# A macaron transformer layer on eight cores: modulation rows issued from GpSimd's queue, x ahead of c, and hi products ahead of lo products in the first block

## The diff under test

1. The 56 row transfers go from SP's queue to GpSimd's. They keep their waits and their buffers, and stand after GpSimd's small additions of the start and ahead of its mask work. SP's queue holds only weights from slot 4 on, each with its own wait.
2. x comes in four contiguous parts of two feature blocks (512 KB), ahead of c.
3. ACT's Silu of c stands behind the eight squares; the table load for the square root stands behind the Silu. DVE waits for the Silu behind the additions of the squares.
4. The diagonal matrix is one tensor_tensor of 512 columns in place of four tensor_scalar of 128.
5. In block 0 PE runs the eight hi*hi products first, as soon as the hi parts are there, then the sixteen that need a lo part.
6. Five buffers of the post stage (`rawx`, `rawy`) shrink from 2112 to 2048 elements for each partition.

```diff
-            sp.dma_start(c_row[:, :], c_in).then_inc(c_landed, 16)
-            for k in range(KC):
-                sp.dma_start(xT[:, k, :], xt_in[:, k, :]).then_inc(x_landed[k], 16)
+            for q in range(KC // 2):
+                sp.dma_start(xT[:, 2 * q:2 * q + 2, :], xt_in[q, :, :, :]).then_inc(x_landed[q], 16)
+            sp.dma_start(c_row[:, :], c_in).then_inc(c_landed, 16)
...
-            for n in range(LEAD, LEAD + 3):
-                load(n)
-            rows(0)
-            rows(1)
-            for i in range(1, GU_IT):
-                for j in range(5):
-                    rows(5 * i - 3 + j)
-                load(2 * i + 5)
-                load(2 * i + 6)
-            for n in range(2 * GU_IT + 5, N_FFN1):
-                if n - 2 * GU_IT - 5 + 5 * GU_IT - 3 < N_ADA:
-                    rows(n - 2 * GU_IT - 5 + 5 * GU_IT - 3)
+            for n in range(LEAD, N_FFN1):
                 load(n)
...
+            for s in range(N_ADA):
+                if s >= 2:
+                    pool.wait_ge(ada_used, s - 1)
+                pool.dma_start(ada_ring[:, s % 2, :], ada_t[(2 * KC + s) * P:(2 * KC + s + 1) * P, :]).then_inc(ada_landed[s % 2], 16)
...
-            for b in range(TB):
-                ins = dve.tensor_scalar(tmpB[:, 1, b * P:(b + 1) * P], ident, first_norm[:, 1, b:b + 1], None, ALU.mult)
-            ins.then_inc(diag_ready, 1)
+            dve.tensor_tensor(tmpB[:, 1, :].rearrange("p (b q) -> p b q", b=TB), ident.unsqueeze(1).broadcast_to([P, TB, P]),
+                              first_norm[:, 1, :].unsqueeze(2).broadcast_to([P, TB, P]), ALU.mult).then_inc(diag_ready, 1)
...
+            pe.wait_ge(lead_rounded, 1)
+            pe.wait_ge(h_hi_ready, 1)
+            for n in range(LEAD):
+                if n == LEAD - 1:
+                    pe.wait_ge(rstd_copied, 1)
+                for f in range(2):
+                    pe.matmul(gate_up_bank(n, f), w(n, f * P, P)[0], h1[:, 0, 0, :], start=True, stop=False)
+            pe.wait_ge(lead_split, 1)
+            pe.wait_ge(h_ready, 1)
+            for n in range(LEAD):
+                for f in range(2):
+                    pe.matmul(gate_up_bank(n, f), w(n, f * P, P)[0], h1[:, 1, 0, :], start=False, stop=False)
+                    pe.matmul(gate_up_bank(n, f), w(n, f * P, P)[1], h1[:, 0, 0, :], start=False, stop=False)
+            for k in range(1, KC):
```

More of the change, by code:

```diff
@@ L145, in build @@
         post = ExitStack()
-        raw_x = [twice(f"rawx{s}", [P, WIDE], where=post) for s in range(3)]
+        raw_x = [twice(f"rawx{s}", [P, SLOT], where=post) for s in range(3)]
         mixed = ExitStack()
@@ L157, in build @@
         raw_v = twice("rawv", [P, SLOT], where=post)
-        raw_y = [twice(f"rawy{s}", [P, WIDE], where=post) for s in range(2)]
+        raw_y = [twice(f"rawy{s}", [P, SLOT], where=post) for s in range(2)]
         attention = ExitStack()
@@ L211, in build @@
         lead_rounded, lead_split = sem("lead_rounded"), sem("lead_split")
-        x_landed = [sem(f"x_landed{k}") for k in range(KC)]
+        x_landed = [sem(f"x_landed{q}") for q in range(KC // 2)]
         data_landed, const_landed = sem("data_landed"), sem("const_landed")
@@ L493, in std_of @@
                 act.activation(dst, var, ACT.Sqrt).then_inc(std_ready, 1)
-            act.wait_ge(c_landed, 16)
-            act.activation(c_row[:, :], c_row[:, :], ACT.Silu).then_inc(cact_ready, 1)
             act.wait_ge(data_landed, 32)
-            act.activation(first_norm[:, 1, :], ones_ident[:, 0:TB], ACT.Sqrt)
+            act.activation(first_norm[:, 1, :], ones_ident[:, 0:TB], ACT.Silu)
             for k in range(KC):
-                act.wait_ge(x_landed[k], 16)
+                act.wait_ge(x_landed[k // 2], 16)
                 if k >= 3:
@@ L503, in _ @@
                 act.activation(tmpA[:, k % 2, :] if k else tmpB[:, 0, :], xT[:, k, :], ACT.Square).then_inc(sq_ready, 1)
+            act.wait_ge(c_landed, 16)
+            act.activation(c_row[:, :], c_row[:, :], ACT.Silu).then_inc(cact_ready, 1)
+            act.activation(tail_norm[:, 1, :], ones_ident[:, 0:TB], ACT.Sqrt)
             def lead_part(k):
@@ L742, in _ @@
                 dve.tensor_tensor(tmpB[:, 0, :], tmpB[:, 0, :], tmpA[:, k % 2, :], ALU.add).then_inc(sq_used, 1)
+            dve.wait_ge(cact_ready, 1)
             pro_sum(0, 1)
@@ L1101, in gate_up, with gate_up_bank @@
                 return last
-            for k in range(KC):
+            def gate_up_bank(n, f):
+                return banks[gate_bank(n // 2) + 2 * (n % 2) + f][:, :]
+            pe.wait_ge(lead_rounded, 1)
[12 more added lines that the diff above has]
+            for k in range(1, KC):
                 pe.wait_ge(lead_split, k + 1)
@@ L1106, in _ @@
                 for n in range(LEAD):
-                    if k == 0 and n == LEAD - 1:
-                        pe.wait_ge(rstd_copied, 1)
                     last = gate_up(n, k)
@@ L1531 @@
     for core in range(NCORES):
-        xt = a["x"][order_of_tokens(core)].T.reshape(KC, P, T).transpose(1, 0, 2)
+        xt = a["x"][order_of_tokens(core)].T.reshape(KC // 2, 2, P, T).transpose(0, 2, 1, 3)
         maps.append({"xt": np.ascontiguousarray(xt), "const": constants_of(core), **shared})
```

11 lines of the change are left out of this document (2 added, 9 removed).

## The program it belongs to

```python
c_act = silu(c)
mod = c_act @ ada_w + ada_b
(sh1, sc1, gt1, sh2, sc2, gt2, sh3, sc3, gt3) = split(mod, 9)
h = rms_norm(x, norm_ffn1) * (1 + sc1) + sh1
x = x + 0.5 * gt1 * ((silu(h @ w_gate1) * (h @ w_up1)) @ w_down1)     # d_ff = 2816
h = rms_norm(x, norm_mix) * (1 + sc2) + sh2
x = x + gt2 * hybrid_mixer(h)        # windowed and forgetting attention, gates, w_out
h = rms_norm(x, norm_ffn2) * (1 + sc3) + sh3
x = x + 0.5 * gt3 * swiglu(h, w_gate2, w_up2, w_down2)
return rms_norm(x, norm_final)
```

## Where the time went without the edit

| | us |
|---|---|
| three runs | 657.24, 674.94, 704.6; median 674.94 |
| the profiled execution | 656.71 |
| span of its slowest core, core 6 | 654.9 |
| spans of cores 0, 2, 4, 7 | 638.2, 638.2, 640.5, 641.2 |
| spans of cores 1, 3, 5, 6 | 650.6, 652.4, 651.6, 654.9 |
| PE, DVE, ACT, POOL busy on core 6 | 590.2, 305.8, 163.4, 45.0 |

### One profiled run, no edit

One profiled execution on the slowest core, in us unless ns is written; L12 is line 12 of the kernel. 1 busy time (PEld: TensorE's weight loads), 2 busy tenths in 40 slices (PEclk: granted clock), 3 DMA queues, 4 the chain that ended last, 5 costly groups with the idle time before them and its releaser, 6 DMA issues.

```text
span 654.9 us, 7293 instructions; the slowest of 8 cores (638.2 to 654.9 us)
## 1 busy us (share of the span) xinstructions
PE 590.2 (90%) x3066; PEld 454.0 (69%) x3066; DVE 305.8 (47%) x469; ACT 163.4 (25%) x194; POOL 45.0 (7%) x59
## 2 busy tenths in 40 slices
PE   0699999798977988889879999999999999879995
PEld 0488888677866867778658888996786788433363
DVE  2898536274372552743653423565225646240003
ACT  5334413122131231221321321333124232020001
POOL 0131000000000000000000000000991000000000
PEclk9999999979989899899889999999999999979998
DMA  8999154635535456355372323747999464999991
GB/s 225 332 325 310 44 166 150 224 129 207 191 127 213 140 214 224 129 216 216 98 304 80 145 81 124 312 155 240 329 337 340 174 256 138 323 329 341 352 403 58
DMA packets 27488, 142.49 MB, mean 218 GB/s; under 512 B 3216, under 2 KB 3600, under 8 KB 17216
## 3 DMA queue, kind: packets, MB, share of 16 engines
q1 hardware_dynamic: 27456, 142.03, 61.8%
HBM read 141.75 MB, written 0.26 MB: 217 GB/s over the span
## 4 chain that ended last, share of the span: by engine, by line
PE 52%; DMA 18%; DVE 15%; ACT 8%; issue 5%; SPq 1%; DVEq 0%; ACTq 0%
PE bank L1070 11%; PE bank L1071 11%; PE bank L1072 11%; PE bank L1174 10%; DMA raw<-in_w_stream 10%; DVE ada_ring L713 7%; DMA ada_ring<-in_ada_t 7%; ACT whi_lo L477 6%; PE bank L1184 4%; DVE raw_lo L671 4%; DMA xT<-in_xt 1%; DVE tmpB L776 1%; ACT hid L530 1%; PE bank L1260 1%; PE bank L1193 1%
## 5 line engine op out<-in xcount | busy, mean ns | idle before, releaser
L1070 PE MATMUL bank<-h,whi_lo 128*128 128x512 f32 (+1 forms) x336 | 132.3, 394 | 20.9 <-DVE raw_lo L671 20.8
L671 DVE TENSOR_TENSOR raw_lo<-raw,whi_lo 128x2048 fp32r<-128x2048 f32 (+1 forms) x33 | 73.4, 2227 | 145.6 <-ACT whi_lo L477 145.6
L1071 PE MATMUL bank<-h,whi_lo 128*128 128x512 f32 (+1 forms) x336 | 131.0, 390 | 0.0
L1072 PE MATMUL bank<-h,raw_lo 128*128 128x512 f32 x288 | 115.6, 401 | 0.0
L477 ACT ACTIVATE whi_lo<-raw 128x2048 fp32r<-128x2048 f32 (+1 forms) x33 | 61.3, 1857 | 202.0 <-DMA raw<-in_w_stream 196.8
L1070 PEld LDWEIGHTS bank<-h,whi_lo 128*128 128x128 f32 x336 | 65.1, 194 | 38.3 <-DVE raw_lo L671 23.8
L1070 PE MATMUL bank<-hid,whi_lo 128*128 128x512 f32 (+1 forms) x220 | 79.1, 359 | 7.2 <-DVE raw_lo L671 7.2
L713 DVE SCALAR_TENSOR_TENSOR ada_ring<-ada_ring,c_row 128x1024 f32<-128x1024 f32 x56 | 66.8, 1220 | 32.2 <-DMA ada_ring<-in_ada_t 32.2
L1071 PE MATMUL bank<-hid,whi_lo 128*128 128x512 f32 (+1 forms) x220 | 78.5, 357 | 0.0
L1072 PE MATMUL bank<-hid,raw_lo 128*128 128x512 f32 (+1 forms) x220 | 78.4, 357 | 0.0
L1071 PEld LDWEIGHTS bank<-h,whi_lo 128*128 128x128 f32 x336 | 65.0, 194 | 12.6
(11 more groups left out here) (261 smaller groups left out, 726.0 us busy)
## 6 DMA issues: line engine op xcount, KB each, us to landing
raw<-in_w_stream SPq DMA_DIRECT2D x41, 1024.0 KB, 7.8
ada_ring<-in_ada_t SPq DMA_DIRECT2D x56, 512.0 KB, 4.4
rawz<-in_w_stream SPq DMA_DIRECT2D x8, 1024.0 KB, 6.4
ada_pro<-in_ada_t SPq DMA_DIRECT2D x7, 1024.0 KB, 10.2
rawx<-in_w_stream SPq DMA_DIRECT2D x6, 1024.0 KB, 8.7
rawy<-in_w_stream SPq DMA_DIRECT2D x6, 1024.0 KB, 9.6
rawh<-in_w_stream SPq DMA_DIRECT2D x6, 1024.0 KB, 22.4
lead<-in_w_stream SPq DMA_DIRECT2D x8, 512.0 KB, 11.9
```

What stands on the lines that cost most here:

```text
L671: dve.tensor_tensor(lo_of(n), raw_of(n), hi_of(n).bitcast(F32), ALU.subtract).then_inc(split_done, 1)
L1070: pe.matmul(out_, a[0], b[0], start=first, stop=False)
L1071: pe.matmul(out_, a[0], b[1], start=False, stop=False)
L1072: return pe.matmul(out_, a[1], b[0], start=False, stop=last)
```

## On the chip

New time over old: 0.949, so faster.

| | before | changed |
|---|---|---|
| median of 4 runs each, us | 666.96 | 625.14 |
| lowest and highest | 657.24, 704.6 | 623.57, 641.75 |
| the profiled execution | 656.71 | 625.75 |
| span of its slowest core | 654.9 (core 6) | 624.0 (core 4) |

The changed kernel takes 0.949 of the time, 95% interval 0.940 to 0.958: faster. In some executions the cores of one die run at a lower clock for a time and end some per cent later (704.6 and 641.75 here); ratios are taken without them.

A forecast was written before the change was run, and what follows sets the result against it. A closed loop of rows, loads, rounding and DVE's lo part was taken to set 26.4 us per FFN1 iteration. 656.7 - 2.1 - 29.9 - 11.8 = 612.9, say 613 us; forecast 605 to 621, wider range 605 to 637.

The forecast's parts named there:

- rival 1: FFN1 row requests on GpSimd each wait for a whole DVE instruction, so rows bind; 628 us, chance 0.17.
- rival 3: Post stage gives back a third of the gain, through simultaneous weight demand or less clock; 628 us, chance 0.09.
- Gate and up: FFN1 slots 4 to 21: PE's waits for DVE's lo parts (20.8) and lower clock (9.1) go, 29.9 us.
- Down: FFN1 from slot 22, 300.20 us on before: waits of 7.2 and clock losses of 2.9 and 1.7 go, 11.8 us.
- The start: Before PE's first product: x ahead of c, one-instruction diagonal and hi products first save 0.9, 0.2 and 1.0, sum 2.1 us.
- L and DVE's loop: FFN1: L, a row's request-to-landing time, taken as 5.5 us; DVE's period 9.4 + 2L, 20.4, hidden under PE's 22.
- the limit that I set was 8: FFN1 sign: the prediction is wrong if DVE waits for rows over 8 us an iteration.
- The point of L = 6.3: FFN1: the request-to-landing time of 6.3 us from which rows bind, DVE's period no longer under PE's 22.
- 2.3 + 3L: FFN1: DVE's period beyond L = 7.1 us, when an iteration's third row is late too; 32.3 us at L = 10.
- What follows FFN1: Post stage: 218.9 and 218.5 us on cores 0 and 6, so a gain in FFN1 is passed on whole.
- Rival 2: FFN1: the row loop replaces the old one and the kernel is slower than before; 705 us at L = 10, chance 0.04.
- rival 4: FFN1: something else holds the loads, the period stays near 26 us, only the start gains; 650 to 656 us, chance 0.04.

The follow-up runs named there:

- The rows alone: Kernel before with only the 56 row transfers moved to GpSimd's queue, the start as before; 615.4 to 629.3 us in five executions.
- the start alone: Changed kernel with its rows back in their old places on SP's queue; median 653.0 us, ratio to before 0.993.
- The late rows: Changed kernel with each row request on GpSimd held back by a chain of 20 tiny writes; 664.2 us.
- the sorted rows: Changed kernel with rows on SP's queue, placed between the loads in the order their waits end; median 625.2 us, ratio to before 0.949.
- the gaps: The sorted rows kernel with PE held about 4 us ahead of slots 8 to 20, every second one, alike on all cores; 660.0 to 671.3 us.

## Review

### Why the prediction was right, and where it was not

The way, the cause and the size of the gain in FFN1 came as forecast. The time did not: 625.1 us lies within the range of 605 to 637, but outside the 605 to 621 of the forecast itself, in the part that was added for rivals 1 and 3.

**Gate and up, 29.9 us: right.** From the first product of slot 4 to that of slot 22 it was 228.0 us (core 6) and is 197.8 (core 4): 30.2 less. From 70 to 268 PE is busy for all of 198.00 us at 1.00; the forecast left 198.1. Slot 22 begins at 265.7 to 268.0 on all cores, where 268 stood. The rows alone bring it, and without them it is gone.

**Down, 11.8 us: right in its cause, 1.5 us short.** 42.00 and 82.00 us at 1.00 follow. On the same two cores the part took 135.9 us before and takes 122.6 now, 13.3 less; the post stage begins at 388.3 to 390.6 on all cores, 392 was said, and the spread of 17 us between cores has gone.

**The start, 2.1 us: right in its terms on one core, somewhat short over all.** The rows of core 4 (start us, us):

```profile
14.74 1.04 ACT L490 ACTIVATE c_row<-c_row 128x1024 f32<-128x1024 f32 x1
15.80 1.28 ACT L491 ACT_TABLE_LOAD   x1
...
17.73 0.16 DVE L664 TENSOR_SCALAR first_norm<-bank 128x4 f32<-128x4 f32 x1
...
19.03 0.69 DVE L734 TENSOR_TENSOR tmpB<-ones_ident,first_norm 128x512 f32<-128x512 f32 x1
```

The first product, in the chain of the same core (start us, us):

```profile
23.69 3.75 PE bank L1100 x8
```

Against the earlier trace rows: the variance 18.81 to 17.73, 1.1 where 0.9 was said; the diagonal 0.87 to 0.69, 0.2 as said; the hi products 0.97 where 1.0 was said; the first product at 23.69, where 23.8 stood. That is 2.2 us. But it compares one core with one core, and x lands up to 2 us apart on them. In the mean of the eight cores the first product stands at 23.4 (22.6 to 24.3) in place of 26.1 (25.6 to 27.4), 2.8 us earlier, which fits the 3 us from the rows alone to the whole change and the 4.3 (2 to 7) of the start alone. The way there differed as well. On core 0 DVE's row block, and with it the variance, waits for the first modulation rows and not for the Silu, which ends at 16.09:

```profile
15.03 1.06 ACT L490 ACTIVATE c_row<-c_row 128x1024 f32<-128x1024 f32 x1 [0.79 <-DMA c_row<-in_c_row]
16.47 1.23 DVE L701 SCALAR_TENSOR_TENSOR ada_pro<-ada_pro,c_row 128x1024 f32<-128x1024 f32 x1 [1.36 <-DMA ada_pro<-in_ada_t]
```

The eight hi products take 3.75 us, twice the 1.8 that was given as the least, and so cover the wait for the lo part all the more.

**L and DVE's loop: right, with less room than I thought.** A row lands 5.2 us after its issue on core 4 (3.4 to 10.2), and 4.9 to 5.9 in the medians of the others, where 5.5 was taken. The prediction's other estimate, 3.2 us, lies below the shortest landing. DVE waits for rows 82.7 us between 70 and 310, 7.6 for each 22 us; with the 13.9 of work that makes 21.5, where 20.4 was forecast. Over the cores it is 4.8 to 7.7 for each 22 us from 70 to 268, and the limit that I set was 8. The late rows show what lies behind it, and that 2.3 + 3L holds there. The point of L = 6.3 isn't sharp: the sorted rows took 6.3 us in the median, and DVE waited for them 55.1 us from 72 to 300 (core 5), 5.3 for each 22 us, where 2L - 4.5 gives 8.1. GpSimd's request, over 53 of them from 76.2 to 307.0 (ns min/median/max):

```profile
L412 POOL DMA_DIRECT2D ada_ring<-in_ada_t x53: 530/530/539, 76.2 to 307.0; - x53
```

That ends **rival 1**: while DVE goes from one instruction of 1.2 to 2.3 us to the next, no request takes over 0.54 us, so none waits for a whole one. Its upper end was also set low: at L = 7.8 the prediction's own 2.3 + 3L gives a period of 25.7, not 25.0. Its time of 628 lies near the result, its cause isn't there.

**What follows FFN1: the step that missed.** "A gain in FFN1 is passed on whole" held to 1 or 2 us on cores 2 and 3, whose post stage takes 220.6 and 219.6 us (218.5 and 218.9 in the earlier trace rows). On core 4 it takes 233.4, over my bound of 225: the fall in M_OUT costs 13 us. So the sum for the slowest cores is 2.3 + 30.2 + 13.3 gained up to the post stage and 14.9 given back in it, 30.9 us, which is 654.9 less 624.0. The term that was put at nothing is the last. This is **rival 3's** place and nearly its price (628). Of its causes, cores that arrive together goes with the fall, but isn't shown to bring it. Full rate for longer was disproved by the gaps, and transfers aren't it: core 2 moves 277 GB/s over its post stage at the old pace, core 0 before 278. Against the forecast of 613 stand 625.1 us in the first comparison, and 614.4 on the chip where the fall is rare; 613.6 and 615.4 are the executions without it on the first chip. I argued from two cores of one execution that the post stage takes the same time whenever it begins. Each came to it over 12 us apart from the other core of its pair, so they could not show what happens when the two come together.

**Rival 2** has a real mechanism and wasn't reached; **rival 4** is ruled out by the sorted rows as well as by the change: once no row wait stands ahead of it, the load is free.

What stays open is why the clock falls: why M_OUT, why these pairs and not others, and why on one chip and seldom on another. Arriving in step goes with it (17 of 22 executions, against 1 of 32 of cores that arrive apart, if the 669.6 us are one) but isn't proved as the cause, as no run changed that alone.

### What to carry to other kernels

When a transfer stands behind another's wait in one queue, the wait of the group that is late sets the pace of both: read the issuing queue's own waits, and either sort the queue by due time or give the blocked stream a queue of its own; here both gave the same 625 us. When a stall is removed that differed from core to core, the cores fall into step, and the stage behind it should be costed with a margin for that (here 13 us of 220), not only from cores that came to it apart. Take a theory of a clock or a shared limit to a second chip with its control beside it before believing it.

### What the runs showed of the hardware

The granted clock has a level between 0.50 and 1.00. At 0.81 a matmul of 256 columns in M_OUT took 437 ns in place of 379, and one of FFN2 (`bank<-raw,m_own`) 698 in place of 592. It came to both cores of a pair within the same 16 products, about 138 us into the post stage, and but for the stretches at 0.50 stayed to the end.

The Trainium skill ("TensorE: Matmul & The Clock Gate", Part 1: The HAM clock gate) tells of a current limiter that takes a die to 13/16 of its clock when a third core runs dense matmuls. The level agrees, 0.81 for 0.8125. The condition doesn't: all eight cores ran PE without a pause at 1.00 from 26 to 388 us (362.00 busy of 362.00 on each), and then cores 2 and 3 came back to 1.00 while cores 0 and 1 of the same die had 0.81.

A row of 512 KB from GpSimd took 0.53 us to issue and 5.2 to land (core 4, counted from the start of the issue), where SP's took 4.2; sorted on SP's queue between the loads, the same rows took 6.3.
